# Weight units loaded by threes in an eight-core encoder block: 38 transfers of 3 MiB in place of 114 of 1 MiB

## The edit

Units 3 to 116 are loaded by threes: one transfer writes the three slots of a trio, 128 partitions x 3 x 2048 float32, from three units that stand 1 MiB apart in memory. Its rows are 8192 bytes, as before. Units 0, 1, 2 and 117, 118, 119 are still loaded singly, with semaphores of their own. The ring keeps its 15 slots, as five trios with one semaphore each; a trio is issued when all three units that were in its slots are done. TensorE waits for the landing of the whole trio ahead of each of its units. The other loads stay where they are in SyncE's order.

```diff
-        w_landed = [sem(f"w_landed{n}") for n in range(RAW)]
+        w_landed = [sem(f"w_landed{n}") for n in range(RAW // TRIO)]
+        w_first, w_last = [sem(f"w_first{n}") for n in range(TRIO)], [sem(f"w_last{n}") for n in range(TRIO)]
...
-            def load_unit(u):
+            def load_unit(u, landed):
                 if u >= RAW:
                     sp.wait_ge(unit_done, u - RAW + 1)
-                sp.dma_start(w_raw[:, u % RAW].rearrange("p k n -> p (k n)"), wts[u]).then_inc(w_landed[u % RAW], 16)
+                sp.dma_start(w_raw[:, u % RAW].rearrange("p k n -> p (k n)"), wts[u]).then_inc(landed, 16)
+
+            def load_trio(u):
+
+                if u >= RAW:
+                    sp.wait_ge(unit_done, u - RAW + TRIO)
+                sp.dma_start(w_raw[:, u % RAW:u % RAW + TRIO].rearrange("p t k n -> p t (k n)"),
+                             wts[u:u + TRIO].rearrange("t p n -> p t n")).then_inc(w_landed[u % RAW // TRIO], 16)
...
             for u in range(N_UNITS):
-                load_unit(u)
+                if u < TRIO:
+                    load_unit(u, w_first[u])
+                elif u >= N_UNITS - TRIO:
+                    load_unit(u, w_last[u - N_UNITS + TRIO])
+                elif u % TRIO == 0:
+                    load_trio(u)
                 if u == 8:
...
-                pe.wait_ge(w_landed[s], 16 * (u // RAW + 1))
+                if u < TRIO:
+                    pe.wait_ge(w_first[u], 16)
+                elif u >= N_UNITS - TRIO:
+                    pe.wait_ge(w_last[u - N_UNITS + TRIO], 16)
+                else:
+                    pe.wait_ge(w_landed[s // TRIO], 16 * (u // RAW + (s >= TRIO)))
```

More of the change, by code:

```diff
@@ L67 @@
 RAW = 15
+TRIO = 3
 ZSLOTS = 3
@@ L137, in hybrid_block @@
     oat = at("oat", [P, TILES, P], F32, r_raw + (GRAW + 4) * 8 * KB)
-    assert N_UNITS % RAW == 0
+    assert N_UNITS % RAW == 0 and RAW % TRIO == 0
     slot = [t[:, :] for t in z_slots] + [raw_slots[:, n] for n in range(GRAW)] + [hgd_slot[:, :]]
```

## What the kernel has to compute

```python
n = rmsnorm(h, g_mix)
proj = n @ w_in                                   # 2048 x 3072
u, v, xp = gelu(proj[..., :1024]), gelu(proj[..., 1024:2048]), proj[..., 2048:]
ya = spatial_gating_unit(u, v, ...)               # 128-position blocks, 8 heads
yb = multiscale_pool(xp, ...)                     # trailing means over 2, 4, 8, 16 tokens
h = h + concatenate([ya, yb]) @ w_out             # 2048 x 2048
h = h + memory_cross_attention(h, mem, ...)       # w_q, w_kv (2048 x 4096), w_o; 256 memory tokens
n = rmsnorm(h, g_peer)
q = (n @ w_query).reshape(T, 8, 2, 128)           # 2048 x 2048
s = einsum('thpc,hpkc->thpk', q, sub_keys)        # 128 keys in each of two halves
# top 16 of each half, top 16 of the 256 sums: 8 heads x 16 experts per token
a = gelu(einsum('td,thkd->thk', n, take(peer_u, idx))) * gates
h = h + einsum('thk,thkd->td', a, take(peer_v, idx))
out = rmsnorm(h, g_final)
```

## Where the time went without the edit

| what | value |
|---|---|
| time, median of 3 runs | 775.23 us (774.43 to 776.11) |
| span of the profiled execution, slowest core | 772.5 us (8 cores: 768.7 to 772.5) |
| PE, DVE, ACT, POOL busy | 76%, 44%, 21%, 28% of the span |
| DMA moved | 255.54 MB, mean 331 GB/s |
| `w_raw<-weights` | 120 issues of 1024 KB, 33.4 us from issue to landing (median) |
| waits of SyncE in line 294 for TensorE | 179.7 us in 84 waits |
| granted TensorE clock, mean of the slowest core | 0.868 |

### Its profile

One profiled execution on the slowest core, in us unless ns is written; L12 is line 12 of the kernel. 1 busy time (PEld: TensorE's weight loads), 2 busy tenths in 40 slices (PEclk: granted clock), 3 DMA queues, 4 the chain that ended last, 5 costly groups with the idle time before them and its releaser, 6 DMA issues.

```text
span 772.5 us, 7610 instructions; the slowest of 8 cores (768.7 to 772.5 us)
## 1 busy us (share of the span) xinstructions
PE 589.9 (76%) x2778; PEld 307.2 (40%) x2778; DVE 339.8 (44%) x873; ACT 158.8 (21%) x424; POOL 213.4 (28%) x137
## 2 busy tenths in 40 slices
PE   3999979888899999978868657352460499998864
PEld 1544523333356654433323545252350353543211
DVE  3011010111012110012567999999999996352201
ACT  0110100111112011102202999410680000000001
POOL 3000000000000000000134458868385875344300
PEclk9999988999999999999975659655555579999999
DMA  8999999999999999999999999999999999999993
GB/s 262 334 348 346 332 339 339 346 347 322 350 343 344 337 335 340 343 339 340 337 339 347 337 332 338 344 339 337 333 342 345 331 316 326 341 343 322 338 344 117
DMA packets 36921, 255.54 MB, mean 331 GB/s; under 512 B 5494, under 2 KB 5750, under 8 KB 6007
## 3 DMA queue, kind: packets, MB, share of 16 engines
q1 hardware_dynamic: 18372, 131.86, 50.3%
q0 software_dynamic: 18432, 122.93, 46.7%
q10 hardware_dynamic: 80, 0.26, 0.2%
HBM read 265.81 MB, written 0.52 MB: 345 GB/s over the span
## 4 chain that ended last, share of the span: by engine, by line
PE 37%; DMA 34%; DVE 26%; issue 1%; ACT 0%; POOL 0%; SPq 0%; POOLq 0%; DVEq 0%
DMA w_raw<-weights 23%; DVE raw_slots L951 12%; PE ps_g L1063 10%; PE ps_g L1329 8%; PE ps_g L1049 7%; DMA raw_slots<-peer_v,v_idx 7%; DVE z_slot L951 4%; DMA raw_slots<-peer_u,idx 3%; PE ps_t L1073 3%; DVE ps_x L779 2%; PE ps_x L1123 2%; PE ps_s L1103 2%; DVE acc L985 1%; DVE hgd_slot L951 1%; DVE ob_c L752 1%
## 5 line engine op out<-in xcount | busy, mean ns | idle before, releaser
L1063 PE MATMUL ps_g<-w_raw,op 128*64 128x512 f32 x512 | 124.8, 615 | 24.7 <-DMA w_raw<-weights 24.7
L347 POOL DMA_INDIRECT z_slot<-peer_u,idx x18 | 34.7, 1925 | 383.5 <-DVE idx L730 367.0
L951 DVE SCALAR_TENSOR_TENSOR raw_slots<-raw_slots,n 128x2048 f32<-128x2048 f32 x41 | 92.9, 2291 | 3.4 <-DMA raw_slots<-peer_u,idx 3.2
L347 POOL DMA_INDIRECT raw_slots<-peer_u,idx x41 | 76.5, 1867 | 25.7 <-DVE raw_slots L951 13.9
L1329 PE MATMUL ps_g<-raw_slots,foldc 128*64 128x512 f32 x288 | 67.4, 607 | 8.3 <-DMA raw_slots<-peer_v,v_idx 8.3
L1063 PEld LDWEIGHTS ps_g<-w_raw,op 128*64 128x64 f32 x512 | 33.9, 139 | 84.3 <-issue 50.6
L1049 PE MATMUL ps_g<-w_raw,xg 128*128 128x512 f32 x128 | 57.5, 609 | 12.6 <-DMA w_raw<-weights 12.6
L352 POOL DMA_INDIRECT raw_slots<-peer_v,v_idx x40 | 50.6, 1265 | 47.5 <-PE ps_g L1329 26.4
L1073 PEld LDWEIGHTS ps_t<-cst,ysb 128*128 128x128 f32 x304 | 38.4, 198 | 33.2 <-issue 30.8
L1063 PE MATMUL ps_g<-w_raw,hgd 128*64 128x512 f32 x128 | 36.7, 700 | 14.7 <-DMA w_raw<-weights 14.7
L607 DVE TENSOR_TENSOR h<-h,ps_t 128x256 f32<-128x256 f32 x8 | 3.4, 421 | 100.9 <-PE ps_t L1073 100.9
(11 more groups left out here) (248 smaller groups left out, 821.1 us busy)
## 6 DMA issues: line engine op xcount, KB each, us to landing
w_raw<-weights SPq DMA_DIRECT2D x120, 1024.0 KB, 33.4
memf<-mem_f SPq DMA_DIRECT2D x1, 2048.0 KB, 36.2
x_fm<-x_win SPq DMA_DIRECT2D x1, 1024.0 KB, 7.2
poolw<-pool_w SPq DMA_DIRECT2D x1, 1024.0 KB
keyf<-keys SPq DMA_DIRECT2D x1, 1024.0 KB, 28.3
raw_slots<-peer_u,idx POOLq DMA_INDIRECT x41
raw_slots<-peer_v,v_idx POOLq DMA_INDIRECT x40
z_slot<-peer_u,idx POOLq DMA_INDIRECT x18, 21.1
```

Source lines behind the costliest of these rows:

```text
L347: pool.indirect_dma_start(slot[n % SLOTS], None, peer_u, bass.IndirectOffsetOnAxis(ap=idx[:, i, k:k + 1], axis=0)).then_inc(rows_in[n % SL ...
L951: dve.scalar_tensor_tensor(rows, rows, 1.0, n3[:, :], ALU.mult, ALU.mult, accum_out=dots[:, i, k:k + 1]).then_inc(dot_ok, 1)
L1063: ins = pe.matmul(bank[half, :], a, w, start=j == 0 and n < 2, stop=last and n >= 2)
```

## A guess before measuring

The prediction took DMA bytes over a rate near 340 GB/s as the bound; 0 for the rate, 0 to 5 us added waiting and 0 to 2 us gained overhead came to 1 us in all, 776.3 us, range 769 to 785.

## Measured

New time over old: 1.0195, so slower.

| | before | after |
|---|---|---|
| time, median of 5 runs | 775.23 us (774.43 to 776.11) | 787.62 us (787.33 to 798.52) |
| ratio | | 1.0195, 95% interval 1.0163 to 1.0227 |
| span of the profiled execution, slowest core | 772.5 us | 796.7 us |
| spans of its cores | 768.7 to 772.5 us | 772.6 to 796.7 us |

What follows compares the result with a forecast made beforehand.

Steps and rivals of the forecast that it cites:

- The time is bytes over a rate near 340 GB/s as long as no queue runs empty: Weight and gather stretch: DMA engines busy throughout, so bytes over rate sets the time; one 1 MiB unit takes about 3.1 us.
- The form of a transfer does not set the rate: Weight loads: gathered rows go at the rate of contiguous units, so fewer transfers were expected to gain nothing but SyncE's issue work.
- 0 for the rate: Weight transfers: the term for a changed transfer rate in the predicted sum, put at 0 us.
- At least 8 units are in flight where TensorE is the limit: Weight ring: at least 25.1 us from issue to landing, 8 units; 2 or 3 fewer leave 5, DMA engines stay fed.
- The first gather moves by 5 to 6 us: Query stage: first gather moves from 382.27 to about 388 us; weights come until about 397, so the engines see no gap.
- 1 us in all: Whole kernel: 0 for the rate, 0 to 5 us for later dots and small holes, 0 to 2 us gained in transfer overhead.
- The strongest rival: Weight transfers: 3 MiB transfers lose less between transfers than the 1% the share leaves, giving 771 us; chance of faster 0.27.

## Afterwards

### Why the prediction was wrong

**The main cause of the measured loss, 12.4 us (775.23 to 787.62), is that TensorE's granted clock stood at 0.81 of full speed on pairs of cores in a stage where TensorE has no slack, and what makes this frequent is that TensorE waits for its weights by threes.** With transfers and slots as before and only TensorE waiting by threes the kernel took 1.0104 times the time of before (1.0057 to 1.0152), some 8 us; with only the slots by threes 0.9995 (0.9965 to 1.0026). With the change whole but zeros for the weights ahead of the query stage, so the same waits and matmuls, it took 1.0029 (0.9999 to 1.0059), and in the profiled execution no core stood at 0.81 from 220 to 260 us. On a core of a pair that fell (786.8 us, after 772.3 for the same core before) TensorE ended 290 matmuls between 220 and 280 us in place of 333, slots came free late, and the DMA engines then moved 249 GB/s in place of 346 for 30 us, 8.6 us of transfers. Over all profiled executions, the 18 cores at 0.81 from 220 to 260 us moved 206 to 301 GB/s from 280 to 310 us and the 70 others 324 to 350.

**The second cause is the rate of the changed transfers.** Rows that stand 1 MiB apart in memory came at 334 to 336 GB/s at a DMA share (the busy share of the core's 16 DMA engines) of 0.99 to 1.00, where transfers of 1 MiB came at 338 to 341 on the same chip, and transfers of 3 MiB from three units stored side by side at 340 to 341. For 131.86 MB that is 393.6 us at 335 against 387.8 at 340, up to 5.8 us. An execution of the change in which no core fell to 0.81 behind 220 us took 779.66 us, against 775.05: 4.6 us. So of 12.4 us some 4.6 are the rate, and the remaining 7.8 answer to the hole of 8.6 us and to the 8 us of the wait alone. The split is rough: the 4.6 us are two single executions, and by the run with zeros all that is not the clock comes to 0.3%, 2.3 us, with an interval from 0 to 4.6.

Point by point:

- *The time is bytes over a rate near 340 GB/s as long as no queue runs empty.* The form of the sum held, and both losses are read by it: one is a lower rate, the other an empty queue. The rate is no constant: at a full DMA share it was 334 to 336 for this kernel, and on another chip 333 to 337 for transfers of 1 MiB.
- *The form of a transfer does not set the rate, as gathered rows go at the rate of contiguous units; 0 for the rate.* This step failed, and its term was some 4.6 us in place of 0. Gathered rows stand at scattered addresses and ran at 340 GB/s; rows in steps of exactly 1 MiB lost 1.5%. The rate of one pattern was carried over to another. The Trainium skill, page "DMA: Bandwidth & Descriptors", "Latency and other measured facts", reports lower rates for copies whose rows, one in each partition, stand at large powers of two (207 GB/s at 512 KiB, 164 at 2 MiB). The layout here is another one: the partitions stand 8 KiB apart, and the step of 1 MiB lies between the three rows of one partition. The direction agrees, the size is far smaller: 335 against 340 GB/s.
- *At least 8 units are in flight where TensorE is the limit, 2 or 3 fewer leave 5, so the engines stay fed.* This step failed on the cores that mattered. The count was about right for a TensorE at full clock: a core at 1.00 had at least 14.2 us from issue to landing, 4 to 5 units of 3.1 us, and on all cores at 1.00 the DMA share stayed at 0.97 or more from 280 to 310 us. But the step took the clock of before as given. At 0.81 the reserve was gone, the DMA share from 280 to 310 us was 0.64 to 0.78, and one transfer of 3 MiB, which needs 9.3 us by itself, landed 11.6 us after its issue.
- *The first gather moves by 5 to 6 us and stays within its slack, 9 of 15 us remaining.* At full clock it moved more: in the execution of 779.66 us the first gathers of the eight cores were issued 3.9 to 10.6 us later than those of the profiled execution of before (5.8 on core 4, from 383.97 to 389.75 us). The slack was also smaller than said: when the first gather went out before, at 382.27 us, the weight queue had 3.33 MB left, 9.8 us at 340 GB/s. It was enough in that execution, where the DMA share from 384 to 420 us stayed at 0.98 or more on every core, so here the outcome came right by margins that had partly been misjudged. It was not always enough: with only TensorE waiting by threes, a core that kept its full clock around 220 to 310 us sent its first gather at 396.5 us, and its DMA share from 390 to 400 us was 0.66. On the pairs that fell in the profiled execution of the change the gather went out between 396.8 and 415.6 us.
- *1 us in all, range up to 785.* The sum had 0 for the rate (4.6 us measured) and no term for the clock (about 8 us). The strongest rival was put on the faster side: a gain from transfers of 3 MiB, 771 us, where the strongest effect was a loss of clock.

Part of the warning stood in the profile of before: TensorE busy 59.35 of 60 us from 220 to 280 us at a clock of 1.00, so that any fall of it in that stage had to come out as time; and 24 short waits (at most 1.8 us) from 90 to 330 us that the change was bound to lump into few long ones.

That waiting by threes brings the loss is shown by the run with the wait alone and by the run that freed slots alone, and over all executions: of 44 of the kernel before 4 were over 1% above the median of their chip, and of 31 with TensorE waiting by threes and real weights 26. How it does so is not shown. On one core the order was a wait of 5.5 us, the clock at 1.2 GHz, a backlog worked off without pause, then 0.81. But other cores had waits of 7 to 8 us and still stood at 1.00 from 220 to 310 us, and some stood at 0.81 from 20 to 50 us on, when the only long wait had been the one for the first weights, which the kernel before has too. The kernel before had executions in which pairs of cores had a mean clock of 0.827 to 0.842, at next to no cost (775.24 to 778.64 us, on a chip where its median was 775.78). Whether waiting by threes brings more falls, or later ones, or makes them last into the stage without slack, stays open, as does which pair falls and when it comes back. That zero weights took the 0.81 away, and left no core of the kernel before with a mean clock under 0.862, speaks for a limit that depends on the data. The Trainium skill, page "TensorE: Matmul & The Clock Gate", Part 1, says so of its peak-current limit.

### What to carry to other kernels

A DMA-bound kernel can hide an engine with no slack in one stage: price every change that lumps its work by what happens there if its clock falls. Batch the issue of loads if it helps, but let the consumer wait for the smallest piece: freeing slots by threes cost nothing here, waiting for landings by threes cost 1.0% by itself. When transfers are merged, keep the source contiguous: the same 3 MiB ran at 335 GB/s with rows 1 MiB apart and at 340 in one piece.

### What was not expected of the hardware

- A granted clock of 0.81 held for long on a pair of cores (4 and 5, from about 144 to 290 us) while the other pair of the same die stood at 1.00 from 220 to 280 us. With zero weights in the stages ahead of the query stage no core of the profiled execution stood there, and in nine of ten executions no core had a mean clock under 0.838.
- The same 0.81 cost next to nothing in other stages: four cores near 0.81 up to 190 us took 774.7 to 778.7 us, beside 774.5 to 776.2 us for the rest, and two cores at 0.81 from 330 to 400 us took 777.0 and 777.7 us.
- Busy share and rate of the DMA engines are different things: a share of 1.00 went with 334 and with 341 GB/s.
